# A two-layer decoder step: operands handed over chunk by chunk, and a new order of the first loads

**Profile.** The page is one execution under the profiler, slowest core; times in us unless marked ns, Lnnn a source line. Parts: engine busy times, 40 slices in busy tenths (PEclk is TensorE's granted clock), DMA queues, the critical chain, the costliest instruction groups (busy, mean ns, idle before and its releaser), DMA issues.

```text
span 1979.9 us, 27278 instructions
## 1 busy us (share of the span) xinstructions
PE 1809.9 (91%) x10086; PEld 1465.4 (74%) x10086; DVE 1512.4 (76%) x1580; ACT 1177.6 (59%) x1054; POOL 18.2 (1%) x73
## 2 busy tenths in 40 slices
PE   5988789999799869999989999999999999999997
PEld 2866479999688757676766767766688877887885
DVE  2667555554699578989898998989888787887884
ACT  1233223443345238778888788887767677676673
POOL 2000000000000000000000000000000000000000
PEclk8879899999899869999999999999999999999998
DMA  9587786555812518999999999999999899898880
GB/s 297 197 271 243 274 278 199 183 176 185 276 59 83 204 64 302 397 386 384 384 389 384 391 394 380 388 387 382 377 338 364 326 339 347 319 364 334 325 310 22
DMA packets 246105, 579.27 MB, mean 293 GB/s; under 512 B 10478, under 2 KB 122550, under 8 KB 246013
## 3 DMA queue, kind: packets, MB, share of 16 engines
q1 hardware_dynamic: 245005, 573.98, 79.6%
q0 software_dynamic: 1024, 4.25, 0.7%
HBM read 574.79 MB, written 4.35 MB: 293 GB/s over the span
## 4 chain that ended last, share of the span: by engine, by line
PE 66%; DVE 18%; issue 7%; ACT 5%; DMA 2%; SPq 1%; DVEq 1%; ACTq 0%; PEldq 0%
PE banks L909 17%; PE banks L480 15%; DVE w_lo L1719 12%; PE banks L897 11%; PE banks L867 4%; ACT w_hi L1164 4%; PE banks L726 3%; PE banks L747 2%; DMA ring<-in_ada_w_dram 1%; PE banks L853 1%; PE banks L813 1%; PE banks L509 1%; PE banks L831 1%; PE banks L552 1%; PE banks L497 1%
## 5 line engine op out<-in xcount | busy, mean ns | idle before, releaser
L1719 DVE TENSOR_TENSOR w_lo<-ring,w_hi 128x2048 fp32r<-128x2048 f32 x420 | 945.5, 2287 | 146.0 <-ACT w_hi L1164 146.0
L1164 ACT CAST w_hi<-ring 128x2048 fp32r<-128x2048 f32 x420 | 798.8, 1912 | 265.7 <-PE banks L909 168.8
L909 PE MATMUL banks<-w_hi,x_s 128*128 128x512 f32 x672 | 279.1, 415 | 45.4 <-DVE w_lo L1719 39.8
L897 PE MATMUL banks<-w_hi,g_buf 128*128 128x512 f32 x784 | 282.4, 401 | 5.2 <-DVE w_lo L1719 2.7
L909 PE MATMUL banks<-w_hi,x_m 128*128 128x512 f32 x896 | 282.9, 392 | 2.3 <-DVE w_lo L1719 2.3
L909 PE MATMUL banks<-w_lo,x_s 128*128 128x512 f32 x672 | 264.7, 394 | 0.0
L480 PE MATMUL banks<-h_hi,w_hi 128*128 128x264 f32 x736 | 220.0, 299 | 31.6 <-DVEq L442 29.2
L897 PE MATMUL banks<-w_lo,g_buf 128*128 128x512 f32 x560 | 219.1, 391 | 0.0
L480 PE MATMUL banks<-h_lo,w_hi 128*128 128x264 f32 x736 | 216.0, 294 | 0.0
L480 PE MATMUL banks<-h_hi,w_lo 128*128 128x264 f32 x736 | 215.6, 293 | 0.0
L1030 ACT CAST w_hi<-ring 128x1024 fp32r<-128x1024 f32 x124 | 121.4, 1031 | 155.4 <-PE banks L480 72.4
(11 more groups left out here) (355 smaller groups left out, 1972.5 us busy)
## 6 DMA issues: line engine op xcount, KB each, us to landing
ring<-in_moe_w_dram SPq DMA_DIRECT2D x420, 1024.0 KB, 7.3
ring<-in_ada_w_dram SPq DMA_DIRECT2D x48, 1024.0 KB, 7.2
ring<-in_ffn_w_dram SPq DMA_DIRECT2D x30, 1024.0 KB, 5.5
ring<-in_attn_w_qkv_dram SPq DMA_DIRECT2D x12, 1024.0 KB, 11.9
ring<-in_conv_w_pw_dram SPq DMA_DIRECT2D x12, 1024.0 KB, 9.7
ring<-in_cache_k_dram SPq DMA_DIRECT2D x16, 512.0 KB, 7.7
ring<-in_cache_v_dram SPq DMA_DIRECT2D x16, 512.0 KB, 6.1
ring<-in_attn_w_o_dram SPq DMA_DIRECT2D x4, 1024.0 KB, 7.5
```

The source lines that it names most:

```text
L897: mm = pe.matmul(out_b[:, b, :], g, y, start=(p == 0 and t == 0 and i == 0), stop=(p == NCH - 1 and t == 2 * last + 1 and i == len(g_passe ...
L909: mm = pe.matmul(bk[:, b, :], x, y, start=(k == 0 and i == 0), stop=(k == KC - 1 and i == len(x_passes(k, hi, lo)) - 1), skip_group_check= ...
L1164: act.copy(w_unit(n)[0], ring[:, pos_of(n), :]).then_inc(ev("moe_hi_ready"), 1)
L1719: dve.tensor_tensor(lo, ring[:, pos_of(n), :], hi.bitcast(F32), ALU.subtract).then_inc(ev("moe_lo_ready"), 1)
```

**Timings so far.**

- median of three runs: 1978.18 us
- the profiled execution: its own time, and its span: 1981.71 us, 1979.9 us
- PE (TensorE matmul) busy: 1809.9 us, 91% of the span
- DVE (VectorE) busy: 1512.4 us, 76%
- ACT (ScalarE) busy: 1177.6 us, 59%
- DMA, mean over the span: 293 GB/s
- PE busy in 0 to 60 us: 32.65 us
- 96 matmuls of two feed-forward or convolution blocks, in mid-stage (at 599.38 us): 11.60 us
- from 800 us on: mean DMA rate: 347 to 387 GB/s

**Reference program.**

```python
m = (silu(c) @ ada_w + ada_b).reshape(6, D)      # shift, scale, gate, twice
h = x * (1 + scale) + shift
x = layernorm(alpha * x + (1 + gate) * sublayer(h), ln_g, ln_b)
...
u = a * sigmoid(g)                                # a, g = split(h @ w_pw1 + b)
y = silu(layernorm(depthwise_conv(u) + b, g, b)) @ w_pw2
...
out = (silu(h @ w1) * (h @ w3)) @ w2              # dense, and per expert
```

**Modification.** The first three norms and the first modulation no longer finish the whole operand. ScalarE converts one chunk of it at a time (in the third norm a pair), with the shift (at the start also the scale) taken in by its bias and scale, and the first block of the next stage (`dense_first`) takes the chunks as they come: for each chunk the high and low weights times the high operand, into two banks, and after the last chunk the high weights times the low operand. The centring runs ahead of the last weight split. The affine that makes the next residual goes to ScalarE, later. Of four modulation rows beside a norm, three stay there and the fourth comes after the first block. A modulation load now has rows of 512 columns (2 KB) for half of the features, and the first half frees its slot by itself. At the start the first ring loads go out ahead of the parameters, the tokens behind the first, and the first projection block ahead of the fourth modulation row.

```diff
         def ada(layer, j):
+
             for half in range(2):
-                block(("ada", layer, j, half), ada_w[layer], j * 512 + half * 256, split=False)
+                src = ada_w[layer][half * 512:(half + 1) * 512, j * 512:(j + 1) * 512].rearrange("(k p) n -> p k n", p=P)
+                stream.append((("ada", layer, j, half), [(0, SLOTW, 4, src, None)], "pe"))
...
-        for j in range(4):
+        for j in range(3):
+            ada(0, j)
+        qkv_block(0)
+        ada(0, 3)
+        for j in range(1, 4):
             qkv_block(j)
...
+            def dense_first(s, stage, at, behind=None, low_at=None):
+
+                low_at = low_at or at
+                wait_split(s)
+                two = [group((s, m)) for m in range(2)]
+                for k in range(KC):
+                    pe.wait_ge(ev(stage + "_hi_ready"), at(k))
+                    for m in range(2):
+                        hi, lo = halves(s, k, m)
+                        pe.matmul(two[m][:, 0:T], hi, h_hi[:, k, :], start=(k == 0), stop=False, skip_group_check=True)
+                        pe.matmul(two[m][:, 0:T], lo, h_hi[:, k, :], start=False, stop=False, skip_group_check=True)
+                for m in range(2):
+                    for k in range(KC):
+                        if m == 0:
+                            pe.wait_ge(ev(stage + "_lo_ready"), low_at(k))
+                        hi, _lo = halves(s, k, m)
+                        mm = pe.matmul(two[m][:, 0:T], hi, h_lo[:, k, :], start=False, stop=(k == KC - 1), skip_group_check=True)
...
-            pe.wait_ge(ev("h_ready"), 1)
-            dense([("qkv", j) for j in range(4)], h_hi, h_lo)
+            dense_first(("qkv", 0), "qkv_x", lambda k: k // 4 * 5 + 2 + k % 4, low_at=lambda k: k // 4 + 1)
+            dense([("qkv", j) for j in range(1, 4)], h_hi, h_lo)
...
-            pe.wait_ge(ev("h_ready"), 2)
             for j in range(FF // 256):
-                dense([("f1", j), ("f3", j)], h_hi, h_lo)
-                if j == 0:
+                if j:
+                    dense([("f1", j), ("f3", j)], h_hi, h_lo)
+                else:
+                    dense_first(("f1", j), "ffn_x", norm_chunk)
+                    dense([("f3", j)], h_hi, h_lo)
+                    ada_rows(*beside_norm[0][3])
...
-            turn("u_p", lambda c: up[:, c, TP:TP + CW - 1], CW - 1, 2)
-            turn("u_s", lambda c: us[:, c, :, CW - 1], NS, 2)
-            norm(2, ydw, sq, beside=beside_norm[2])
-            pe.wait_ge(ev("conv_ready"), 2)
+
+            def turn_u():
+                pe.wait_ge(ev("u_ready"), 1)
+                turn("u_p", lambda c: up[:, c, TP:TP + CW - 1], CW - 1, 2)
+                turn("u_s", lambda c: us[:, c, :, CW - 1], NS, 2)
+
+            norm(2, ydw, sq, beside=beside_norm[2], between=turn_u)
...
+            def stream_operand(n, stage, beside):
+
+                for c in range(KC):
+                    act.wait_ge(ev("x_rooted"), 4 * n + c // 2 + 1)
+                    act.activation(h_hi[:, c, 0:TP], hT[:, c, 0:TP], ACT.Identity, bias=fuse_b[:, c, 0:1]).then_inc(ev(stage + "_hi_ready"), 1)
+                    if c == 0:
+                        act.wait_ge(ev("x_samples_ready"), n + 1)
+                        act.copy(h_hi[:, :, TP:T], hT[:, :, TP:T]).then_inc(ev(stage + "_hi_ready"), 1)
+                for f in beside[1:3]:
+                    ada_row(*f)
...
+            def norm_stream(n, z, stage, behind, beside):
+
+                centre(n, z)
+                split_behind(behind)
+                settle()
+                for c in range(4):
+                    step(dve.tensor_scalar(hT[:, c, 0:TP], z[:, c, 0:TP], fuse_a[:, c, 0:1], None, ALU.mult))
+                step(dve.tensor_tensor(t8[:, :, :], z[:, :, TP:T], fuse_a[:, :, 1:9], ALU.mult))
+                root(n)
+                announce("ln_done")
+                step(dve.tensor_tensor(t8[:, :, :], t8[:, :, :], rstd[:, TP:T].unsqueeze(1).to_broadcast([P, KC, NS]), ALU.mult))
+                for p in range(4):
+                    c = slice(2 * p, 2 * p + 2)
+                    if p == 2:
+                        dve.wait_ge(ev("weighted_ready"), 4 * n + 4)
+                    step(dve.tensor_tensor(hT[:, c, 0:TP], hT[:, c, 0:TP], rstd[:, 0:TP].unsqueeze(1).to_broadcast([P, 2, TP]),
+                                           ALU.mult), ev("x_rooted"))
+                    if p == 0:
+                        settle()
+                        step(dve.tensor_tensor(hT[:, :, TP:T], t8[:, :, :], fuse_b[:, :, 1:9], ALU.add), ev("x_samples_ready"))
...
+            stream_loads(0)
+            sp.dma_start(kx_tok, x_prompt[0].rearrange("(i p) d -> p i d", p=P)).then_inc(ev("x_loaded"), 16)
+            sp.dma_start(kx_s[0:NS, :], x_sample[:, 0, :]).then_inc(ev("x_loaded"), 16)
+            stream_loads(1)
```

More of the change, by code:

```diff
@@ L494, in ada_rows @@
                     wait_slot(pe, name)
[L495 to L499, removed]
+                    for k in range(4):
+                        mm = pe.matmul(bk[32 * k:32 * k + 32, :], cT[:, 4 * half + k, :], slot_of(name, 512)[:, k, :],
+                                       start=(half == 0), stop=(half == 1), skip_group_check=True)
+                    if half == 0:
+                        mm.then_inc(ev("ada_first_half_used"), 1)
+                        ada_first_half[0] += 1
+                        used[index[name]] = (ev("ada_first_half_used"), ada_first_half[0])
+                    else:
+                        slot_done(name)
                 filled(mm)
@@ L541, in mean_behind, with norm @@
                 return behind
-            def norm(i, z, s, rest=(KC - 2, KC - 1), beside=()):
+            def norm(i, z, s, rest=(KC - 2, KC - 1), beside=(), between=None):
                 for c in rest:
                     mean_chunk(i, z, c)
-                for f in beside[:1]:
+                first = 1 if between is None else 0
+                for f in beside[:first]:
                     ada_rows(*f)
+                if between is not None:
+                    between()
                 for part in range(PARTS):
@@ L553, in norm @@
                 mm.then_inc(ev("stats_filled"), 1)
-                for f in beside[1:]:
+                for f in beside[first:3]:
                     ada_rows(*f)
             stat, stat2 = banks[:, 6, :], banks[:, 7, :]
[L559 to L564, removed]
+            pe.wait_ge(ev("ident_ready"), 1)
             pe.wait_ge(ev("silu_c_ready"), 1)
@@ L576, in _ @@
                 filled(mm)
+            pe.wait_ge(ev("params_loaded"), 16 * 10)
+            bk = group("prm")
+            for i, r in enumerate((128, 80, 128, 120)):
+                mm = pe.transpose(bk[:, i * P:i * P + r], rows[0:r, i, :], ident[0:r, 0:r])
+            filled(mm)
             pe.wait_ge(ev("cT_ready"), 1)
@@ L753, in _ @@
             for j in range(4):
-                dense([("p1", j), ("p1g", j)], h_hi, h_lo)
-                if j == 0:
+                if j:
+                    dense([("p1", j), ("p1g", j)], h_hi, h_lo)
+                else:
+                    dense_first(("p1", j), "conv_x", norm_chunk)
+                    dense([("p1g", j)], h_hi, h_lo)
+                    ada_rows(*beside_norm[1][3])
                     pe.wait_ge(ev("state_loaded"), 32)
@@ L1011, in free, with norm @@
                 act.wait_ge(psum_drained, where[name] + 1)
-            def norm(i, z, s):
+            def norm(i, z, s, beside=(), weighted=False):
                 for part in range(PARTS):
@@ L1017, in norm @@
                     act.activation(s[:, c, :], z[:, c, :], ACT.Square).then_inc(ev("ln_squares_ready"), 1)
+                for f in beside[:1]:
+                    ada_row(*f)
+                if weighted:
+                    for c in range(4, KC):
+                        act.activation(hT[:, c, 0:TP], z[:, c, 0:TP], ACT.Copy, scale=fuse_a[:, c, 0:1]).then_inc(ev("weighted_ready"), 1)
                 act.wait_ge(ev("stats_filled"), 2 * i + 2)
@@ L1043, in operand, with keep, ada_row, affine @@
                     act.copy(h_hi[:, c, :], hT[:, c, :]).then_inc(ev("h_hi_ready"), 1)
+            def keep(name, dst, src):
+                act.copy(dst, src(see(name))).then_inc(ev("act_kept"), 1)
+            def ada_row(layer, j):
+                keep(("ada", layer, j), arow[(layer * 12 + j) % 4], lambda bk: bk[:, :])
+            def stream_operand(n, stage, beside):
[6 more added lines that the diff above has]
+                for f in beside[1:3]:
+                    ada_row(*f)
+            def affine(n, g, b):
+                act.wait_ge(ev("z_rooted"), n + 1)
+                for c in range(KC):
+                    act.activation(xT[:, c, :], zT[:, c, :], ACT.Identity, bias=prm[:, b + c:b + c + 1],
+                                   scale=prm[:, g + c:g + c + 1]).then_inc(ev("affine_ready"), 1)
             act.wait_ge(ev("c_loaded"), 32)
@@ L1047, in _ @@
             split(("qkv", 0))
```

(133 more changed lines are left out.)

47 lines of the change are left out of this document (27 added, 20 removed).

**Estimate beforehand.** Where the change acts, TensorE was taken to bound the kernel, with its waits at the start of each stage. Start 14, first two norms 14 and third norm 8 gave 36 us: 1942 us, range 1928 to 1960.

**After the run.** The edit saved 1.1% of the run time.

The changed kernel takes 1955.64 us (median of four runs, 1953.29 to 1959.17) against 1977.7 for the kernel before (median of four, 1975.13 to 1978.64); the ratio is 0.9885, with a 95% interval of 0.9873 to 0.9896. The profiled execution took 1959.17 us, with a span of 1957.4. Both profiled executions lie some 4 us above the medians of their kernels, so what follows compares points of the two traces with each other.

The account below looks back on a forecast made before the run.

Parts of the forecast that it names:

- the expert stage goes as before, only earlier: From about 750 us on the expert stage runs unchanged, so what is won ahead of it should reach the end.
- The gain ahead of the experts: Start, first two norms and third norm together, ahead of the expert stage: 36 us won.
- The start: Kernel start, up to the first projection matmul: shorter way and earlier loads together win 14 us.
- a shorter way: From the last modulation load's use to the first projection matmul: about 3 us instead of 11.1, 8 us won.
- earlier loads: At the start, loads issued some 6 us earlier; despite a projection block and tokens going ahead, the queue returns about 6 us.
- The first two norms: Reciprocal to first matmul 3.7 us for 11.8, 8 won; late row costs 1.86, clock spares 1: 7 each, 14 both.
- the third: Third norm: the 11 us gap shrinks to about 5, moved turning wins about 4, late row costs 1.86: sum 8 us.
- the slow clock in the 96 matmuls: Behind each of the first two norms, the shorter gap spares part of the first 96 matmuls' slow start: 1 us.
- The forecast's other side: Loads still end at 40 us, and hand-overs in first blocks plus late rows eat each norm's gain: 1984 us; slower 0.03.

**Why the prediction was right in its range and wrong in its sum.**

The time forecast was 1942 us in a range of 1928 to 1960; measured were 1955.64. The kernel became 22 us faster because TensorE's waits and its time at a low clock ahead of the expert stage shrank, by 35.4 us in the traces, and it missed the 36 us of the forecast because the expert stage then took 12.9 us longer. That the time still lies in the range is luck: the range was wide enough, but no reason given for it had a loss in the expert stage.

**The step that failed: the expert stage goes as before, only earlier.** It does not. The change brings a new tile of 4 bytes per partition, for an early Silu, and sets it in the middle of the tile list, between the moving operands of the expert matmuls (`w_hi`, `w_lo`) and their stationary ones (`x_s`, `x_m`, `g_buf`). The latter move by 32 bytes, and the 128x512 matmuls then follow one another every 233 ns instead of every 227. Where TensorE sets the pace this goes straight into the time: some 2.6 us in each of four large items, and with the smaller items ahead of them 12.9 us in all, by which the lead falls between the first expert matmul (35.4) and the end (22.5). This is the main cause of the measured outcome being 13 us short of the forecast: with the early Silu writing an unused column of another tile and no new tile, the changed kernel took 1942.6 us and the spacing was 227 ns; and the old kernel with nothing but an unused tile of 4 bytes at that place took 1991.4 us, 12 more than without it.

What matters about the place is the distance between the two operands. In the old kernel `w_hi` and `x_m` begin 79104 bytes apart, 309 times 256. Shifts of the stationary tiles by 32, 64 and 128 bytes took 1955.6, 1956.9 and 1953.7 us; a shift by 256 took 1942.0; and with the tile ahead of `w_hi`, so that both move by 32 together, it was 1942.3. Padding of 32 bytes ahead of the expert tiles alone, without the new tile, gave 1954.5. A diff that adds a tile must therefore be read for what lies behind it, and the expert stage of the old kernel showed no sign of this cost.

**The gain ahead of the experts came out near its sum, 35.4 us for a forecast of 36, in part by luck, as terms that missed made up for each other.** (Without the new tile the whole gain by the medians is 36.6 us.) The start gave 9.4 for 14; the second norm gave 10.0 for 7, and the attention stage, of which the forecast said nothing, 2.0, where this stage differs by up to 5.8 us among traces of the changed kernel and its variants. The two terms of the start, forecast as 8 us from a shorter way and 6 from earlier loads, gave 7.7 and 1.6. The last modulation load ends its use at 40.16 us and the first projection matmul comes at 43.52, 3.4 later instead of 11.1. The first modulation load was indeed issued 6.0 us earlier (at 1.56 us for 7.60). But the use of the last one begins at 38.22 us instead of 40.28 and ends at 40.16 instead of 41.80: its row's loads were issued only at 29.31 us, behind a block of projection weights, the tokens and small loads, of which that of the page table alone held the issuing queue for 9.48 us (a timeline of that queue):

```profile
15.91 9.48 SPq L2156 DMA_DIRECT2D pages_sb<-in_page_table_dram  x1
...
29.31 1.43 SPq L2188 DMA_DIRECT2D ring<-in_ada_w_dram  x2
```

From 20 to 30 us the DMA queues moved 323 GB/s, where the kernel before moved 356. The 6 us were an error of size: the forecast named the block and the tokens put ahead and took nothing off for them, and it did not see that the small loads would hold the queue. Whether another order of the small loads would give them back was not tried.

**The first two norms** were forecast at 7 us each and gave 8.3 (of which 1.4 were lost again in the feed-forward, where the first matmuls of a run of 960 went every 0.22 us for 0.12, at a granted clock of 0.59 from 296.3 to 300 us) and 10.0; **the third** at 8 and gave 7.6. The way from the reciprocal to the first matmul shrank from 11.8 to 3.6 us in the first two norms, where 3.7 had been estimated, and from 11.0 to 5.4 in the third, where it was 5. The second norm won more than its gap: the forecast had counted 1 us for the slow clock in the 96 matmuls behind it, and the granted clock over the stretch rose from 0.82 to 0.90, from 0.87 to 0.99 in the first norm.

**Which part of the change earns it.** With the first block of each stage held until the whole high operand was there, and all else kept, the time was 1974.1 us. So the start on the first chunk is worth 17 to 18 us, half of the gain ahead of the experts; the shorter chain ahead of it (centring before the last weight split, a product in place of an affine, the turns beside the centring) and the start's order carry what is left, the other half, and were not measured apart. The start on the first chunk saves some 3 us of waiting at each of the three norms, and beyond that time at a low clock: over the first norm the granted mean is 0.99 with chunks and 0.88 without, that is, less time at the lower of its two levels, 1.2 and 2.4 GHz, after a gap. The Trainium skill, "TensorE: Matmul & The Clock Gate", section "What's actually happening", says that the throttled state is the default and that activity lifts it; the lower mean behind the longer gap agrees.

**The forecast's other side**, loads that still end at 40 us and hand-overs that stall TensorE at a low clock, came true only in part: the loads gained 1.6 us of 6, and at the start of the kernel the first matmuls went every 0.22 us until 46.5 us, while behind the norms the chunks came fast enough (the matmuls behind the first norm follow one another every 0.12 us from 277.97 on).

**What to carry to other kernels.**

A stage that waits for its whole operand paid twice here, in the wait (about 3 us at a norm) and in the clock of its first matmuls (another 1 to 3 us); a block whose matmuls run through the operand chunk by chunk took both back. When a change adds or resizes a tile, even by four bytes, compare the spacing of the longest matmul runs in stages that it doesn't touch, and keep the distance of moving and stationary operands as it was: set new tiles behind both or ahead of both, or pad to 256 bytes. A lead that is measured point by point through two traces shows at once whether a gain was not made or was made and lost.

**What was not expected of the hardware.**

Matmuls with 512 float32r columns and a new stationary operand each came every 227 ns where both operands' tiles lie a multiple of 256 bytes apart in the partition, and every 232 to 233 ns at 32, 64 or 128 bytes beside that. The Trainium skill, "TensorE: Matmul & The Clock Gate", section "Step-by-step: what each phase is for", says that loading the next tile's weights takes no SBUF read bandwidth from the running matmul. Here the weight loads and the matmuls overlap, and their relative place changes the pace by 2.7%, so by this measurement they are not quite independent of each other. What in the memory causes it no run here shows.

Matmuls of 264 columns show the same, though their mean hides it. There the moving operand's chunks lie 1056 bytes apart, four times 256 and 32, so the chunks of one operand pass through every multiple of 32 bytes beside 256, with or without a shift. In the second feed-forward product the moving operand `g_hi_f` was shifted by the same 32 bytes against `w_hi`, and its first 264 matmuls took 32.03 us for 32.00. But by the start times in the two traces the matmuls of one chunk come at a pace of their own, and the shift hands it on to the next place in the row (mean ns from matmul to matmul, by the chunk's number modulo eight):

| chunk | 0 | 1 | 2 | 3 | 4 | 5 | 6 | 7 |
|---|---|---|---|---|---|---|---|---|
| before | 119.3 | 121.3 | 120.8 | 122.5 | 119.8 | 123.6 | 121.6 | 121.5 |
| after | 121.0 | 120.7 | 122.6 | 119.8 | 123.6 | 121.5 | 121.4 | 118.6 |

The lower row is the upper one moved by one chunk, within 0.7 ns, and the mean over all 528 matmuls is 121.3 ns in both. With the new tile set ahead of `w_hi`, so that the weights move and the operand `h_hi` of the first feed-forward product does not, the same happens there in the other direction: the 124.0 ns of its last chunk are found at the first (123.7). No tile behind `g_buf` is in use in these products, so here it is the place of the two operands of a matmul against each other that counts, and the wide matmuls fit the same reading. The expert operands are cut at multiples of 256 bytes, so there every matmul of 512 columns has the same offset and a shift slows all of them.
